# A mixer and MoE layer in fp32 on one Trainium2 core: bias tiles through copied rows, value projection in two contraction halves, two ScalarE instructions moved

## The chip, the cores and the metric

The kernel runs on one core of one Trainium2 chip. The metric is the device time of one execution in microseconds. The time before is the median of three runs. All times below are microseconds from the start of the profiled span unless they say otherwise.

## What is computed

One layer of a hybrid encoder on x (1024 tokens, 1024 channels), all in fp32. Cut to what matters:

```python
h = layer_norm(x) * (1.0 + scale) + shift          # scale, shift from silu(c) @ ada_w + ada_b
proj = h @ w_in                                    # qa, ka, va, qb, kb, vb, gl
bias = bias_table[rel_bucket(kp[None, :] - qp[:, None])]   # depends on key position - query position only
oa = diff_attention(qa, ka, va, ...)               # 4 heads, two softmax maps each, + bias, block-causal
ob = swa_sinks(qb, kb, vb, ...)                    # 8 heads, a window of 128 keys, + bias, a sink logit per head
merged = g[:, :, 0] * (oa @ w_branch_a) + g[:, :, 1] * (ob @ w_branch_b)   # g = sigmoid(gl)
y = merged @ w_out
x = layer_norm(ALPHA * x + gate * y, ln_g, ln_b)
# router: scores = sigmoid(ht @ router_w), best of 4 groups, top 2 of its 4 experts
y = moe(h, ...)                                    # 16 experts, silu(x @ w1) * (x @ w3) @ w2
out = layer_norm(ALPHA * x + gate * y, ln_g, ln_b)
```

The bias of branch A for query p of a 128-row block and key column j is the table entry number (j - p) plus a constant. So the tile `biasA` (128 x 4 heads x 1024) has the same 1,151 values of a head in every row, each row shifted by one against the one above. `biasB` (128 x 8 heads x 256) is made in the same way.

## The kernel before

The program is written per engine, with semaphores by hand; each engine runs its list in order. fp32 products are made as three fp32r matmuls (`split_product`, L1463 to L1467): high by high, low by high, high by low parts. Each operand is split by a ScalarE cast (`WH <- WR`, L750) and a VectorE subtraction (`WL`, L988).

**Projection.** The weight columns are cut into 17 chunks of 1 MB (`chunks`): two of keys A (`ka`), two of values A (`va`), two of queries A (`qa`), one of keys and values B (`kv`), two of queries B (`qb`), eight of gate logits (`gl`). Chunk `ci` uses buffer `ci % 2`. SP loads it with `load_chunk(ci)` (L490), which first waits with `used(sp, ci - 2)` until TensorE has done the chunk that had the buffer. ScalarE casts it in `high(ci)`, VectorE subtracts in `low(ci)`; both are called behind the last group of chunk `ci - 2`. TensorE works through `groups`, four per chunk: group `g` fills PSUM bank `g % 8` and first waits until group `g - 8` has been evicted, by ScalarE (L789) or VectorE (L1024) in turn. `proj_mm` counts finished groups, `proj_a` and `proj_v` evictions. A `va` chunk holds all 8 contraction slices of 256 value columns; a group makes two token tiles of 128 x 256 with h transposed (`hTh`, `hTl`) as the stationary operand, 48 matmuls of 256 columns. In all other chunks the weights are stationary and the matmuls are 512 columns wide.

**Bias.** A small matmul makes the table by distance (`btab`, 12 heads x 1152). SP stores it to `bias_d` in DRAM and loads it back skewed (`skewA`, `skewB`, L509 and L510): row p begins at entry p, 3 MB in all. That is the mirror image of the wanted tile, as the shift can only be upward in one access pattern, so behind chunk 1 TensorE multiplies it by the exchange matrix `flip` in 12 groups (`fl`, L1496) of one plain fp32 matmul (two records each in the profile), and ScalarE and VectorE evict them into `biasA` and `biasB`. GpSimd then writes the mask into both (L649, L652). VectorE adds the bias to the logits in the attention stage, which begins behind the projection.

**Behind the attention.** For each of 8 token tiles: output product (48 matmuls, `WOH`/`WOL`), residual and two layer norms on VectorE (`post_v` counts them) with two Sqrt on ScalarE (L873, L875), ScalarE's scaling of X (L877), the transposes of h on TensorE (L1690) and their eviction (L881), then the router product of the tile (`route_rows`, L1659) into a bank as four partial sums, which ScalarE copies to `part` (`part_take`, L869) and TensorE adds up (`route_sum`, L1666). When all tiles are done ScalarE makes the scores with a Sigmoid (L885), VectorE ranks them, and the expert loop begins (L893, L1341, L1465 to L1467, L1748 on), the last third of the span.

Of the kernel before, what the change touches and what calls it, by code (L numbers as in the profile page):

```python
# [10 lines left out]
F32 = mybir.dt.float32  # L11
# [7 lines left out]
P = 128  # L19
D = 1024  # L20
S = 1024
NT = S // P
# [20 lines left out]
def mixer_moe_kernel(nc, x, c, ada_w, ada_b, w_in, lam, subln_w, sinks, w_a, w_b, w_out,  # L43
# [8 lines left out]
    with ctx:  # L52
# [6 lines left out]
        bias_d = nc.dram_tensor("bias_by_distance", [12, TAB], F32)  # L59
        mod_d = nc.dram_tensor("ada_mod", [12, BANK], F32)  # L60
# [55 lines left out]
        flip = at("flip", 200, [P, P])  # L116
        skewA = at("skewA", 104, [P, H_A, S])
        skewB = at("skewB", 136, [P, H_B, 256])
# [222 lines left out]
        for ci in range(NPC):  # L341
            kind, i = chunks[ci]
            for q in range(4):
                k2 = ("kb" if q < 2 else "vb") if kind == "kv" else kind
                eng_ = "a" if kind == "gl" or len(groups) % 2 else "v"
                groups.append((ci, k2, 4 * i + q if kind != "kv" else q % 2, eng_))
            if ci == 1:

                FLIP0 = len(groups)
                groups += [(ci, "fl", q, "va"[q % 2]) for q in range(12)]  # L350
            if ci == 8:

                groups += [(ci, "vt", 0, "v"), (ci, "vt", 1, "a")]
# [4 lines left out]
        LAST = [max(g for g in range(NGRP) if groups[g][0] == ci) for ci in range(NPC)]  # L358

        def used(eng, ci):  # L360

            if ci < NPC:
                eng.wait_ge(proj_mm, LAST[ci] + 1)
            else:
                eng.wait_ge(merge_mm, 8 * (ci - NPC + 1))
# [5 lines left out]
        def chunk_src(ci):  # L371

            kind, i = chunks[ci]
            if kind == "br":
                lo_ = WR[ci % 2][:, :].rearrange("p (g k n) -> p g k n", g=2, k=4)
                c0 = i * 256
                return [(lo_[:, 0], wa_rows[:, :, c0:c0 + 256])] + [
                    (lo_[64 * j:64 * j + 64, 1], wb_rows[j][:, :, c0:c0 + 256]) for j in range(2)]
            v = WR[ci % 2][:, :].rearrange("p (k n) -> p k n", k=NK)
# [35 lines left out]
        def proj_dst(g):  # L415

            _, kind, q, _ = groups[g]
            if kind == "va":
                return Va[:, 2 * (q % 4):2 * (q % 4) + 2, (q // 4) * 256:(q // 4) * 256 + 256], 1.0
# [11 lines left out]
            if kind == "fl":  # L431
                return flip_group(q)[1], 1.0
# [19 lines left out]

        def flip_group(g):

            if g < 8:
                return (skewA[:, g // 2, (g % 2) * 512:(g % 2) * 512 + 512], biasA[:, g // 2, (g % 2) * 512:(g % 2) * 512 + 512])
            g -= 8
            return (skewB[:, 2 * g:2 * g + 2, :].rearrange("p h n -> p (h n)"),
                    biasB[:, 2 * g:2 * g + 2, :].rearrange("p h n -> p (h n)"))
# [14 lines left out]
        def _(sp):  # L474
# [34 lines left out]
            sp.dma_start(skewA[:, :, :], bass.AP(bias_d, 0, [[1, P], [TAB, H_A], [1, S]])).then_inc(btab_in, 16)  # L509
            sp.dma_start(skewB[:, :, :], bass.AP(bias_d, H_A * TAB + 768, [[1, P], [TAB, H_B], [1, 256]])).then_inc(btab_in, 16)  # L510
            sp.wait_ge(ada_ev, 1)
            load_adab(sp, 1)
            for ci in range(2, NPC + 2):
                load_chunk(ci)
            used(sp, NPC - 1)
# [129 lines left out]
        def _(pool):  # L645
            nc.gpsimd.memset(eps1[:, :], EPS).then_inc(eps_set, 1)
            for g in range(FLIP0 + 10, FLIP0 + 12):
                pool.wait_ge(proj_a if groups[g][3] == "a" else proj_v, taken(g))
# [77 lines left out]
        def _(act):  # L726
            act.dma_start(cc[:, :], c.rearrange("a (k p) -> p (a k)", p=P)).then_inc(c_in, 16)
            for dst, src in [(relb[:, :], rel_bias), (onehot[:, :], onehot_h), (flip[:, :], flip_h),
                             (lamb[:, :, :], bass.AP(lam.tensor, 0, [[0, P], [64, 4], [1, 64]])),
                             (sinkc[:, :], bass.AP(sinks.tensor, 0, [[0, P], [1, H_B]])),  # L730
                             (subc[:, :], subln_w.rearrange("a (p o) -> p (a o)", o=1))]:
                act.dma_start(dst, src).then_inc(small_in, 16)
# [40 lines left out]
            for g, (ci, kind, q, eng_) in enumerate(groups):  # L773
                if eng_ == "a":
                    act.wait_ge(proj_mm, g + 1)
                    if kind == "gl":
                        d, hf = q // 2, q % 2
                        n = d * 2 + hf
                        if n >= 2:
                            act.wait_ge(gst_out[n % 2], 16 * (n // 2))  # L780
                        nc.scalar.activation(gst[:, n % 2, :], bank(g % 8), ACT.Sigmoid).then_inc(proj_a, 1)  # L781
                        act.wait_ge(proj_a, taken(g))
                        act.dma_start(gate_d[d, hf], gst[:, n % 2, :]).then_inc(gst_out[n % 2], 16)
                    else:
                        dst, scale = proj_dst(g)
                        src = bank(g % 8)
                        if kind == "va":
                            src = src.rearrange("p (t n) -> p t n", t=2)
                        nc.scalar.activation(dst, src, ACT.Copy, scale=scale).then_inc(proj_a, 1)  # L789
                if g == LAST[ci] and ci < NPC - 1:  # L790
                    high(ci + 2)

# [78 lines left out]
            for t in range(NT):  # L871
                act.wait_ge(post_v, POST * t + 6)
                nc.scalar.activation(rstd[:, 0:1], rstd[:, 0:1], ACT.Sqrt).then_inc(post_a, 1)  # L873
                act.wait_ge(post_v, POST * t + 13)
# [3 lines left out]
                if t >= 1:  # L878
                    part_take(t - 1)
                act.wait_ge(h2T_mm, t + 1)  # L880
                nc.scalar.copy(h2T[:, :, :].rearrange("p k q -> p (k q)"), bank(4, BANK, 2)).then_inc(h2T_ev, 1)  # L881

            part_take(NT - 1)
# [46 lines left out]
        def _(dve):  # L930
# [80 lines left out]
            dve.wait_ge(small_in, 96)  # L1011
# [5 lines left out]
            for g, (ci, kind, q, eng_) in enumerate(groups):  # L1017
                if eng_ == "v":
                    dst, scale = proj_dst(g)
                    src = bank(g % 8)  # L1020
                    if kind == "va":
                        src = src.rearrange("p (t n) -> p t n", t=2)
                    dve.wait_ge(proj_mm, g + 1)
                    v.tensor_scalar(dst, src, scale, None, ALU.mult).then_inc(proj_v, 1)  # L1024
                if g == LAST[ci] and ci < NPC - 1:
                    low(ci + 2)

            dve.wait_ge(mask_set, 4)
            for u in range(32 + 1):
                if u == 6:  # L1030
                    low(NPC + 1)
                if u < 32:
                    h, i = u // NT, u % NT
                    n = P * (i + 1)
                    for m in range(2):
# [3 lines left out]
                        if u == 0:  # L1039
                            dve.wait_ge(proj_mm, NGRP)  # L1040
# [377 lines left out]
        def _(pe):  # L1418
# [38 lines left out]
            pe.wait_ge(small_in, 96)  # L1457
# [15 lines left out]
            for k in range(NK):  # L1473
# [3 lines left out]
                for g in range(4):  # L1477
# [3 lines left out]
                    if k == NK - 1:  # L1481
                        last.then_inc(proj_mm, 1)
            for g, (ci, kind, q, eng_) in enumerate(groups):
                if ci == 0:
                    continue
                if groups[g - 1][0] != ci:
# [3 lines left out]
                if g >= 8:  # L1490
                    pe.wait_ge(proj_a if groups[g - 8][3] == "a" else proj_v, taken(g - 8))
                out_ = bank(g % 8)
                if kind == "fl":
                    if q == 0:
                        pe.wait_ge(btab_in, 32)
                    mm(out_, flip[:, :], flip_group(q)[0], start=True, stop=True).then_inc(proj_mm, 1)  # L1496
                    continue
                if kind == "vt":
# [8 lines left out]
                    continue  # L1507
                wh = WH[ci % 2][:, :].rearrange("p (k n) -> p k n", k=NK)
                wl = WL[ci % 2][:, :].rearrange("p (k n) -> p k n", k=NK)
                if kind == "va":  # L1510
                    for t in range(2):
                        rows = slice((2 * (q % 4) + t) * P, (2 * (q % 4) + t + 1) * P)
                        for k in range(NK):
                            last = split_product(out_[:, t * 256:(t + 1) * 256], hTh[:, k, rows], hTl[:, k, rows], wh[:, k, :],
                                                 wl[:, k, :], k == 0, k == NK - 1)
                    last.then_inc(proj_mm, 1)
                    continue
# [290 lines left out]
```

## Time and profile before

| | |
|---|---|
| median of three runs | 1428.81 us (1424.56 to 1432.2) |
| profiled execution, its own time | 1430.67 us |
| its span | 1428.8 us |
| TensorE busy | 89% |
| VectorE busy | 64% |
| ScalarE busy | 47% |
| mean granted TensorE clock | 0.951 of full speed |

The span runs from the first to the last instruction of the profiled execution. Busy shares are means over stages that have different limits; a row of the trace gives the start, the duration, the engine, the line of the kernel and the tiles. The matmul durations are modelled and overlap, so the step from one start to the next is the rate. The granted clock is the share of TensorE's full clock of 2.4 GHz that it was allowed.

### The profile page before, as it was taken

The numbers are of one execution on the slowest core, as the hardware profiler recorded it, in microseconds if no ns is written. First come the engines' busy times: TensorE is split into PE (matmuls) and PEld (weight loads), VectorE is DVE, ScalarE is ACT, GpSimd is POOL, SyncE is SP. The second block draws the span as 40 slices with busy tenths as digits, with TensorE's granted clock in tenths as the row PEclk, the third lists the DMA queues.
The fourth block names the chain that finished last, engine by engine and source line by source line (L and its number), as shares of the span: only waits on it lengthen the run. The fifth ranks groups of instructions, "written<-read, shape, count | busy, mean of one in ns | idle before, by whom it ended". The sixth has DMA issues, their size and how long they took to land.

```text
span 1428.8 us, 19296 instructions
## 1 busy us (share of the span) xinstructions
PE 1276.8 (89%) x6504; PEld 1018.2 (71%) x6504; DVE 918.6 (64%) x1395; ACT 676.7 (47%) x1063; POOL 221.1 (15%) x146
## 2 busy tenths in 40 slices
PE   4899999999996988999999963999999999999960
PEld 2579888888884556777877852777777777777750
DVE  5521121110014665656768887999999999999968
ACT  3521111122125676871121221677777777777743
POOL 0000000000000000000000001244443434544420
PEclk9799999999998999999999985999999999999985
DMA  9321112133235441002453357969992739367335
GB/s 360 121 80 57 60 30 59 58 105 103 81 111 177 178 184 60 2 31 83 125 188 130 132 206 276 355 211 373 373 367 60 235 75 371 79 197 255 81 77 215
DMA packets 105342, 225.72 MB, mean 158 GB/s; under 512 B 15764, under 2 KB 37524, under 8 KB 103240
## 3 DMA queue, kind: packets, MB, share of 16 engines
q1 hardware_dynamic: 91144, 188.20, 36.8%
q0 software_dynamic: 7632, 27.79, 8.3%
q10 hardware_dynamic: 6512, 9.01, 1.8%
q8 instruction: 35, 0.57, 0.2%
q14 instruction: 19, 0.16, 0.0%
HBM read 189.78 MB, written 35.20 MB: 157 GB/s over the span
## 4 chain that ended last, share of the span: by engine, by line
PE 84%; DVE 9%; DMA 3%; issue 2%; ACT 1%; SPq 0%; DVEq 0%; ACTq 0%; POOLq 0%
PE ps L1465 19%; PE ps L1467 19%; PE ps L1466 19%; PE ps L1748 4%; PE ps L1749 3%; PE ps L1752 3%; PE ps L1548 3%; DMA A<-in_ada_w_dram 2%; PE ps L1613 2%; PE ps L1573 2%; PE ps L1428 1%; DVE sig L1369 1%; PE ps L1533 1%; PE ps L1599 1%; PE ps L1738 1%
## 5 line engine op out<-in xcount | busy, mean ns | idle before, releaser
L893 ACT CAST RH<-EXP 128x1024 fp32r x312 | 328.1, 1053 | 127.4 <-PE ps L1467 60.7
L1341 DVE TENSOR_TENSOR RL<-EXP,RH 128x1024 fp32r<-128x1024 f32 x312 | 365.1, 1217 | 1.3 <-ACT RH L893 1.1
L988 DVE TENSOR_TENSOR WL<-WR,WH 128x2048 fp32r<-128x2048 f32 x20 | 45.8, 2291 | 236.3 <-ACT WH L750 236.3
L1465 PE MATMUL ps<-hTh,WH 128*128 128x512 f32 x480 | 188.2, 392 | 0.0
L1467 PE MATMUL ps<-hTl,WH 128*128 128x512 f32 x480 | 187.8, 391 | 0.0
L1466 PE MATMUL ps<-hTh,WL 128*128 128x512 f32 x480 | 187.8, 391 | 0.0
L1465 PE MATMUL ps<-RH,xTh 128*128 128x512 f32 x416 | 163.9, 394 | 4.2 <-DVE RL L1341 4.2
L1467 PE MATMUL ps<-RL,xTh 128*128 128x512 f32 x416 | 162.8, 391 | 0.0
L1466 PE MATMUL ps<-RH,xTl 128*128 128x512 f32 x416 | 162.5, 391 | 0.0
L665 POOL COPY idx_c<-idx_u 128x1 uint32<-128x1 uint32 x1 | 0.4, 363 | 773.4 <-DVE idx_u L1300 773.4
L1465 PEld LDWEIGHTS ps<-hTh,WH 128*128 128x128 f32 x480 | 90.8, 189 | 20.1 <-issue 1.3
L1466 PEld LDWEIGHTS ps<-hTh,WL 128*128 128x128 f32 x480 | 90.9, 189 | 18.9
L1467 PEld LDWEIGHTS ps<-hTl,WH 128*128 128x128 f32 x480 | 90.7, 189 | 18.8
L750 ACT CAST WH<-WR 128x2048 fp32r<-128x2048 f32 x20 | 38.2, 1908 | 131.5 <-DMA WR<-in_w_in_dram 76.0
L705 POOL COPY idx_sc<-idx_s 128x1 uint32 (+1 forms) x25 | 75.7, 3028 | 145.1 <-DVE ysb L1355 145.1
L1465 PEld LDWEIGHTS ps<-RH,xTh 128*128 128x128 f32 x416 | 78.5, 189 | 24.8 <-DVE RL L1341 9.4
L1467 PEld LDWEIGHTS ps<-RL,xTh 128*128 128x128 f32 x416 | 78.4, 188 | 16.7
L1466 PEld LDWEIGHTS ps<-RH,xTl 128*128 128x128 f32 x416 | 78.6, 189 | 15.5
L1748 PE MATMUL ps<-RH,hhTh 128*128 128x512 f32 x208 | 84.0, 404 | 0.7
L1749 PE MATMUL ps<-RL,hhTh 128*128 128x512 f32 x208 | 81.5, 392 | 0.0
L1041 DVE CUSTOM_DVE_ANT_0 L<-ps,biasA 128x128 f32<-128x128 f32 (+7 forms) x64 | 45.9, 755 | 44.3 <-PE ps L1548 44.2
L781 ACT ACTIVATE gst<-ps 128x512 f32<-128x512 f32 x32 | 19.1, 596 | 98.4 <-PE ps L1467 98.4
(313 smaller groups left out, 2337.4 us busy)
## 6 DMA issues: line engine op xcount, KB each, us to landing
EXP<-in_exp_w_dram SPq DMA_DIRECT2D x45, 2048.0 KB, 13.0
A<-in_ada_w_dram SPq DMA_DIRECT2D x8, 2048.0 KB, 14.2
WR<-in_w_in_dram SPq DMA_DIRECT2D x14, 1024.0 KB, 5.4
gates<-gst ACTq DMA_DIRECT2D x32, 256.0 KB, 2.0
A<-in_ada_w_dram SPq DMA_DIRECT2D x8, 1024.0 KB, 8.4
gin<-gates SPq DMA_DIRECT2D x32, 256.0 KB, 2.9
xs<-in_x_dram SPq DMA_DIRECT2D x4, 1024.0 KB, 10.2
WOR<-in_w_out_dram SPq DMA_DIRECT2D x2, 2048.0 KB, 7.7
```

What stands on the lines that cost most here:

```text
L705: nc.gpsimd.tensor_copy(idx_sc[:, :], idx_s[:, c:c + 1] if first else idx_s[:, bass.ds(c, 1)]).then_inc(wpool, 1)
L893: nc.scalar.copy(RH[ch % 4][:, :], EXP[:, bass.ds(off + ch * 1024, 1024)]).then_inc(chunk_hi, 1)
L988: v.tensor_tensor(WL[ci % 2][:, :], WR[ci % 2][:, :], WH[ci % 2][:, :].bitcast(F32), ALU.subtract).then_inc(w_lo, 1)
L1041: v.tensor_tensor_reduce(L[:, u % 3, m, 0:n], bank(2 * m, n), biasA[:, h, S - n:S], -1.0, BIG, ALU.add, ALU.min, nmA[:, u, m:m + 1]).then_ ...
L1341: v.tensor_tensor(RL[ch % 4][:, :], EXP[:, bass.ds(off + ch * 1024, 1024)], RH[ch % 4][:, :].bitcast(F32), ALU.subtract).then_inc(chunk_lo, 1)
L1465: mm(out_, lh, rh, start=first, stop=False)
L1466: mm(out_, ll, rh, start=False, stop=False)
L1467: return mm(out_, lh, rl, start=False, stop=last)
L1548: last = mm(ps[:, 2 * m * BANK + c0:2 * m * BANK + c0 + w], Qa[rows, h, i * P:(i + 1) * P], Ka[rows, h, c0:c0 + w], start=True, stop=True)
L1748: mm(bank(5 + n), hhTh[:, k, :], RH[k][:, cols], start=(k == 0), stop=False)
L1749: mm(bank(5 + n), hhTh[:, k, :], RL[k][:, cols], start=False, stop=False)
L1752: last = mm(bank(5 + n), hhTl[:, k, :], RH[k][:, n * BANK:(n + 1) * BANK], start=False, stop=(k == 3))
```

## The change

- The skewed loads, the `flip` matrix and the 12 flip groups go. SP instead copies the table inside DRAM, behind the load of chunk 4: each head's row 128 times, into `rowsA_d` (4 x 128 x 1152) and `rowsB_d` (8 x 128 x 384). Behind chunk 6 it waits for both copies and loads `biasA` and `biasB` with a row step one element shorter than the row, so that row p begins p entries earlier. GpSimd's mask waits for these loads.
- The two value chunks are cut by the contraction, not by columns: chunk 2 holds slices 0 to 3 of all 512 value columns, chunk 3 slices 4 to 7. TensorE makes the first half of all eight token tiles into eight banks (`va_half(0, t)`), then the second half tile by tile (`va_half(1, t)`); a group is then one token tile of 128 x 512, in matmuls of 512 columns. `proj_mm` counts one more for the end of the first half (`done`, `VA0`). Chunk 2 has no groups of its own, so `high(4)` and `low(4)` are called directly behind `high(3)` and `low(3)`.
- In the post-norm loop ScalarE calls `part_take(t - 1)` behind the first Sqrt of tile t and no longer behind the scaling of X; and in front of the last `part_take` it does a Sigmoid of one column, which brings the load of the Sigmoid table there.

```diff
-        skewA = at("skewA", 104, [P, H_A, S])
-        skewB = at("skewB", 136, [P, H_B, 256])
+        rowsA_d = nc.dram_tensor("bias_rows_a", [H_A, P, TAB], F32)
+        rowsB_d = nc.dram_tensor("bias_rows_b", [H_B, P, 384], F32)
...
             if ci == 1:
-
-                FLIP0 = len(groups)
-                groups += [(ci, "fl", q, "va"[q % 2]) for q in range(12)]
+            if ci == 3:
+                VA0 = len(groups)
+                groups += [(ci, "va", t, "va"[t % 2]) for t in range(NT)]
...
+        def done(g):
+
+            return g + 1 + (g >= VA0)
...
-                eng.wait_ge(proj_mm, LAST[ci] + 1)
+                eng.wait_ge(proj_mm, VA0 + 1 if ci == 2 else done(LAST[ci]))
...
             sp.wait_ge(btab_out, 16)
-            sp.dma_start(skewA[:, :, :], bass.AP(bias_d, 0, [[1, P], [TAB, H_A], [1, S]])).then_inc(btab_in, 16)
-            sp.dma_start(skewB[:, :, :], bass.AP(bias_d, H_A * TAB + 768, [[1, P], [TAB, H_B], [1, 256]])).then_inc(btab_in, 16)
             sp.wait_ge(ada_ev, 1)
             load_adab(sp, 1)
             for ci in range(2, NPC + 2):
                 load_chunk(ci)
+                if ci == 4:
+                    sp.dma_start(rowsA_d.ap(), bass.AP(bias_d, 0, [[TAB, H_A], [0, P], [1, TAB]])).then_inc(btab_out, 16)
+                    sp.dma_start(rowsB_d.ap(), bass.AP(bias_d, H_A * TAB + 768, [[TAB, H_B], [0, P], [1, 384]])).then_inc(btab_out, 16)
+                if ci == 6:
+                    sp.wait_ge(btab_out, 48)
+                    sp.dma_start(biasA[:, :, :], bass.AP(rowsA_d, P - 1, [[TAB - 1, P], [P * TAB, H_A], [1, S]])).then_inc(btab_in, 16)
+                    sp.dma_start(biasB[:, :, :], bass.AP(rowsB_d, P - 1, [[383, P], [P * 384, H_B], [1, 256]])).then_inc(btab_in, 16)
...
                 if g == LAST[ci] and ci < NPC - 1:
                     high(ci + 2)
+                    if ci == 1:
+                        high(4)
...
             for t in range(NT):
                 act.wait_ge(post_v, POST * t + 6)
                 nc.scalar.activation(rstd[:, 0:1], rstd[:, 0:1], ACT.Sqrt).then_inc(post_a, 1)
+                if t >= 1:
+                    part_take(t - 1)
...
                 nc.scalar.activation(X2[:, t, :], X2[:, t, :], ACT.Copy, scale=ALPHA).then_inc(x2_scaled, 1)
-                if t >= 1:
-                    part_take(t - 1)
...
+            nc.scalar.activation(warm[:, 3:4], ident[:, 0:1], ACT.Sigmoid)
             part_take(NT - 1)
...
+            def va_half(f, t):
+
+                wh_ = WH[f][:, :].rearrange("p (k n) -> p k n", k=4)
+                wl_ = WL[f][:, :].rearrange("p (k n) -> p k n", k=4)
+                rows_ = slice(t * P, (t + 1) * P)
+                for k in range(4 * f, 4 * f + 4):
+                    last = split_product(bank((VA0 + t) % 8), hTh[:, k, rows_], hTl[:, k, rows_], wh_[:, k % 4, :],
+                                         wl_[:, k % 4, :], k == 0, k == NK - 1)
+                if f or t == NT - 1:
+                    last.then_inc(proj_mm, 1)
...
+                if g == VA0:
+                    pe.wait_ge(w_lo, 3)
+                    for t in range(NT):
+                        h = VA0 + t - 8
+                        pe.wait_ge(proj_a if groups[h][3] == "a" else proj_v, taken(h))
+                        va_half(0, t)
```

## Rows read from the trace of the kernel before

**Rows 1.** Busy time by stretch: PE, PEld, DVE, ACT, POOL, PEclk, DMA share, GB/s.

```profile
95.00:150.00 55.00, 55.00 (x398) 49.23 (x397) 11.31 (x12) 9.78 (x12) 2.61 (x5) 1.00 0.12 39
```

**Rows 2.** Chain that ended last, 90 to 110 us: start, duration, what.

```profile
95.33 10.30 PE ps L1496 x24
```

**Rows 3.** TensorE in order of time: start, duration, line, out<-in, shape.

```profile
95.17 7.03 PE L1496 MATMUL ps<-skewA,flip 128*128 128x512 f32 x16
...
105.58 0.28 PE L1466 MATMUL ps<-WH,hTl 128*128 128x256 f32 x1
...
151.54 0.40 PE L1465 MATMUL ps<-hTh,WH 128*128 128x512 f32 x1
...
173.33 0.39 PE L1465 MATMUL ps<-hTh,WH 128*128 128x512 f32 x1
```

**Rows 4.** VectorE and ScalarE in order of time, chunk 2 and chunk 5.

```profile
82.40 2.29 DVE L988 TENSOR_TENSOR WL<-WR,WH 128x2048 fp32r<-128x2048 f32 x1 [8.78 <-ACT WH L750]
...
156.82 1.91 ACT L750 CAST WH<-WR 128x2048 fp32r<-128x2048 f32 x1 [4.48 <-DMA WR<-in_w_in_dram]
158.76 2.29 DVE L988 TENSOR_TENSOR WL<-WR,WH 128x2048 fp32r<-128x2048 f32 x1 [12.09 <-ACT WH L750]
```

**Rows 5.** DMA packets, MB, share of 16 engines, in eight stretches (listed below).

```profile
DMA packets 1040, 1.05 MB, mean 157 GB/s; under 512 B 16, under 2 KB 1040, under 8 KB 1040
q1 hardware_dynamic: 1040, 1.05, 48.1%
...
DMA packets 24, 0.06 MB, mean 28 GB/s; under 512 B 12, under 2 KB 12, under 8 KB 24
...
DMA packets 8, 0.01 MB, mean 3 GB/s; under 512 B 4, under 2 KB 4, under 8 KB 8
...
q1 hardware_dynamic: 530, 2.04, 102.4%
...
q1 hardware_dynamic: 1430, 2.90, 100.7%
...
q0 software_dynamic: 7344, 26.74, 22.9%
...
q10 hardware_dynamic: 6512, 9.01, 1.8%
...
skewB<-bias_by_distance SPq DMA_DIRECT2D x1, 1024.0 KB, 11.4
```

The stretches in order: the load of chunk 3 (105.3 to 112 us, two lines), the store of the table (62.81 to 64.78), a store of modulation rows (558.7 to 561.1), loads of 4 KB rows (445 to 450; 31 of its packets are under 512 B), loads of 2 KB rows (845 to 853; 19 under 512 B), the expert loop (896 to 1400), the whole span (ScalarE's queue), and the landing of skewB in us.

**Rows 6.** All engines in order of time, the last tile and the router's scores.

```profile
852.29 1.28 DVE L1191 SCALAR_TENSOR_TENSOR h<-h,rstd,sh 128x1024 f32<-128x1024 f32 x1
...
853.36 0.61 PE L1666 MATMUL ps<-fold,part 128*128 128x16 f32 x2 [8.52 <-ACT part L869]
...
853.81 1.95 PE L1690 MATMUL ps<-ident,h 128*128 128x128 f32 x8
...
855.79 1.01 ACT L881 COPY h2T<-ps 128x1024 f32<-128x1024 f32 x1 [2.48 <-PE ps L1690]
...
858.00 0.27 ACT L869 COPY part<-ps 128x128 f32<-128x128 f32 x1 [1.20 <-PE ps L1659]
...
858.28 1.28 ACT L885 ACT_TABLE_LOAD   x1
...
858.32 0.61 PE L1666 MATMUL ps<-fold,part 128*128 128x16 f32 x2 [0.38 <-ACT part L869]
859.58 0.28 ACT L885 ACTIVATE sco<-ps 128x128 f32<-128x128 f32 x1
```

**Rows 7.** The same in a steady tile (784.4 to 790.7 us).

```profile
784.46 0.64 PE L1659 MATMUL ps<-h2T,rwz 128*32 128x128 f32 x16
...
786.86 0.20 ACT L875 ACTIVATE rstd<-rstd 128x1 f32<-128x1 f32 x1 [4.26 <-DVE rstd L1183]
...
789.03 0.25 ACT L869 COPY part<-ps 128x128 f32<-128x128 f32 x1
...
790.66 0.29 PE L1666 MATMUL ps<-fold,part 128*128 128x16 f32 x2
```

More of the change, by code:

```diff
@@ L115, in mixer_moe_kernel @@
         xTr = at("xTr", 40, [P, NK, S])
-        flip = at("flip", 200, [P, P])
-        skewA = at("skewA", 104, [P, H_A, S])
-        skewB = at("skewB", 136, [P, H_B, 256])
         hraw = at("hraw", 120, [P, 2, S])
@@ L344, in mixer_moe_kernel @@
                 k2 = ("kb" if q < 2 else "vb") if kind == "kv" else kind
+                if kind == "va":
+                    continue
                 eng_ = "a" if kind == "gl" or len(groups) % 2 else "v"
                 groups.append((ci, k2, 4 * i + q if kind != "kv" else q % 2, eng_))
-            if ci == 1:
-                FLIP0 = len(groups)
-                groups += [(ci, "fl", q, "va"[q % 2]) for q in range(12)]
+            if ci == 3:
+                VA0 = len(groups)
+                groups += [(ci, "va", t, "va"[t % 2]) for t in range(NT)]
             if ci == 8:
@@ L356, in mixer_moe_kernel @@
         NAG = NGRP - NVG
-        LAST = [max(g for g in range(NGRP) if groups[g][0] == ci) for ci in range(NPC)]
+        LAST = {ci: max(g for g in range(NGRP) if groups[g][0] == ci) for ci in range(NPC) if ci != 2}
+        def done(g):
+            return g + 1 + (g >= VA0)
         def used(eng, ci):
             if ci < NPC:
-                eng.wait_ge(proj_mm, LAST[ci] + 1)
+                eng.wait_ge(proj_mm, VA0 + 1 if ci == 2 else done(LAST[ci]))
             else:
@@ L378, in chunk_src @@
                     (lo_[64 * j:64 * j + 64, 1], wb_rows[j][:, :, c0:c0 + 256]) for j in range(2)]
+            if kind == "va":
+                v = WR[ci % 2][:, :].rearrange("p (k n) -> p k n", k=4)
+                return [(v[:, :, :], w_rows[:, 4 * i:4 * i + 4, COL_V:COL_V + VA])]
             v = WR[ci % 2][:, :].rearrange("p (k n) -> p k n", k=NK)
@@ L418, in proj_dst @@
             if kind == "va":
-                return Va[:, 2 * (q % 4):2 * (q % 4) + 2, (q // 4) * 256:(q // 4) * 256 + 256], 1.0
+                return Va[:, q, :], 1.0
             cols = slice((q % 2) * 512, (q % 2) * 512 + 512)
@@ L430, in proj_dst @@
                 return vbT[:, cols], 1.0
-            if kind == "fl":
-                return flip_group(q)[1], 1.0
             if kind == "vt":
@@ L451, in split_by @@
             return k + 1 + k // 2 + 1
[L453 to L459, printed above, removed]
         block = ctx.enter_context(nc.Block())
@@ L646, in _ @@
             nc.gpsimd.memset(eps1[:, :], EPS).then_inc(eps_set, 1)
-            for g in range(FLIP0 + 10, FLIP0 + 12):
-                pool.wait_ge(proj_a if groups[g][3] == "a" else proj_v, taken(g))
+            pool.wait_ge(btab_in, 32)
             nc.gpsimd.memset(biasA[0:64, :, S - 64:S], NEG).then_inc(mask_set, 1)
@@ L727, in _ @@
             act.dma_start(cc[:, :], c.rearrange("a (k p) -> p (a k)", p=P)).then_inc(c_in, 16)
-            for dst, src in [(relb[:, :], rel_bias), (onehot[:, :], onehot_h), (flip[:, :], flip_h),
+            for dst, src in [(relb[:, :], rel_bias), (onehot[:, :], onehot_h),
                              (lamb[:, :, :], bass.AP(lam.tensor, 0, [[0, P], [64, 4], [1, 64]])),
@@ L774, in _ @@
                 if eng_ == "a":
-                    act.wait_ge(proj_mm, g + 1)
+                    act.wait_ge(proj_mm, done(g))
                     if kind == "gl":
@@ L786, in _ @@
                         src = bank(g % 8)
-                        if kind == "va":
-                            src = src.rearrange("p (t n) -> p t n", t=2)
                         nc.scalar.activation(dst, src, ACT.Copy, scale=scale).then_inc(proj_a, 1)
@@ L1010, in _ @@
             low(1)
-            dve.wait_ge(small_in, 96)
+            dve.wait_ge(small_in, 80)
             v.tensor_tensor(lamb[:, 0:3:2, :], lamb[:, 0:3:2, :], lamb[:, 1:4:2, :], ALU.mult).then_inc(lam_v, 1)
@@ L1020, in _ @@
                     src = bank(g % 8)
-                    if kind == "va":
-                        src = src.rearrange("p (t n) -> p t n", t=2)
-                    dve.wait_ge(proj_mm, g + 1)
+                    dve.wait_ge(proj_mm, done(g))
                     v.tensor_scalar(dst, src, scale, None, ALU.mult).then_inc(proj_v, 1)
@@ L1026, in _ @@
                     low(ci + 2)
+                    if ci == 1:
+                        low(4)
             dve.wait_ge(mask_set, 4)
@@ L1039, in _ @@
                         if u == 0:
-                            dve.wait_ge(proj_mm, NGRP)
+                            dve.wait_ge(proj_mm, done(NGRP - 1))
                         v.tensor_tensor_reduce(L[:, u % 3, m, 0:n], bank(2 * m, n), biasA[:, h, S - n:S], -1.0, BIG,
@@ L1456, in _ @@
             pe.wait_ge(xt_raw["v"], 4)
-            pe.wait_ge(small_in, 96)
+            pe.wait_ge(small_in, 80)
             for g in range(3):
@@ L1489, in _ @@
                         pe.wait_ge(btab_ev, 3)
-                if g >= 8:
+                if g >= 8 and kind != "va":
                     pe.wait_ge(proj_a if groups[g - 8][3] == "a" else proj_v, taken(g - 8))
                 out_ = bank(g % 8)
[L1493 to L1497, printed above, removed]
                 if kind == "vt":
@@ L1507, in _ @@
                     continue
+                if kind == "va":
+                    va_half(1, q)
+                    continue
                 wh = WH[ci % 2][:, :].rearrange("p (k n) -> p k n", k=NK)
                 wl = WL[ci % 2][:, :].rearrange("p (k n) -> p k n", k=NK)
[L1510 to L1517, printed above, removed]
                 c0 = {"kb": 0, "vb": P}.get(kind, (q // 2 % 2) * P)
```

## The prediction

> **What bounds the kernel now.** I read the busy time of the edited stretch first, then the chain that ended last, then the time order of TensorE, ScalarE and VectorE around the edited places, and last the DMA counts. In the 55 us that the change edits TensorE is busy for 55.00 us,  a granted clock of 1.00, its upper level of 2.4 GHz [rows 1]. From 95 us to the end of the projection whatever is taken from TensorE's instruction stream is taken from the span, if the weight chunks keep up. In the chain the 24 records of the 12 flip matmuls are one link of 10.30 us [rows 2]; nothing waits inside it. The last tile of the post-norm stage and the router behind it are the other edited place, and there the chain goes from engine to engine [rows 6].
>
> **Part 1, the flips and the value projection.** The flips start at 95.17 us; the second narrow value matmul starts at 105.58, so the first stands at 105.46 with the same step of 0.12 us; chunk 4 starts at 151.54 [rows 3]. Today's 384 value matmuls (2 chunks x 8 tiles x 8 slices x 3 products, 256 columns each) thus take 151.54 - 105.46 = 46.1 us, 0.12 us each. Afterwards there are 192, each 512 columns wide. Chunk 4's products are as wide: 96 of them take 173.33 - 151.54 = 21.79 us when the first of chunk 5 is counted at 173.33, 0.227 us each [rows 3]. So the values take 43.6 us. That hT and not W is the stationary operand should not alter the step: today's narrow ones have hT stationary too, and run without gaps.
>
> The values can start at 95.17, as chunk 2's low half is ready at 82.40 + 2.29 = 84.7 [rows 4] and every bank it opens is taken long before. Chunk 4 then starts at 95.17 + 43.6 = 138.8 instead of 151.5: **12.8 us gained** (10.3 of it the flips, 2.5 the width). If the width brought nothing it would be 10.3.
>
> **Part 2, waits that the order of the halves adds.** Half 0 runs from 95.2 to 117.0, half 1 to 138.8. A weight chunk needs 156.82 - 151.54 = 5.3 us from the end of the chunk whose buffer it takes to its cast, and 158.76 + 2.29 - 156.82 = 4.2 us for cast and subtraction [rows 3, 4]: 9.5 us. Chunk 3 follows the end of chunk 1: ready at 104.7, due at 117.0. Chunk 4 follows half 0: ready at 126.5, due at 138.8. ScalarE and VectorE now stand in the cast of chunk 4 until then, and behind them are the eight value evictions; the first is due when chunk 4 opens bank 0 at 138.8, so 12 us are left for eight. I cost this at nothing. Without that cover each late microsecond would be one of TensorE's.
>
> **Part 3, the bias through DRAM.** The two skewed loads go from their old place, where nothing waited for them, and two DRAM-to-DRAM copies come in behind chunk 4's load, then a wait on SP, then two loads of the same 3 MB. The loads need at most 11.4 us by today's skewB [rows 5], are issued at about 160.6 with chunk 6 and are due only at attention, more than 200 us later; SP's next duty is chunk 7 at 182. Nothing. POOL's memsets move from 106 to 175 us and are needed as late.
>
> The copies are the risk, because chunk 5 stands behind them on SP's queue. They write 4 x 128 x 4608 B and 8 x 128 x 1536 B, 3.9 MB. How many engines do they get? A DMA writes one completion record per engine that it uses: chunk 3's load has 16 small packets beside 1024 of data, the table store from 12 partitions has 12 beside 12, the store of modulation rows from 4 partitions has 4 beside 4 [rows 5]. The count follows the outermost size (16 divides 128, then 12, then 4). The copies' outermost sizes are 4 and 8, so I take 4 and 8 engines: 128 rows of 4608 B on each of four engines and 128 rows of 1536 B on each of eight. I let the eight include the four; if they don't, the second copy costs nothing. The Trainium skill, DMA: Bandwidth & Descriptors (Why a DMA increments its semaphore by 16 and not by 1; Rules for kernel authors), has the same: the engines are the largest number up to 16 that divides the slowest dimension, the lowest-numbered ones, and a small outermost dimension confines the whole DMA. By that rule alone the two copies share four engines and chunk 5 queues behind both; the completion counts agree with its first half, and no row here shows which engines they are.
>
> Price of a row on one engine, from shares of 16 engines: 1 KB 0.481 x 16 x 6.7 us / 1024 = 50 ns; 2 KB 1.007 x 16 x 8 / 1411 = 91 ns; 4 KB 1.024 x 16 x 5 / 499 = 164 ns [rows 5]. Going on in line, 4608 B cost 182 ns and 1536 B 71 ns: 128 x 0.182 + 128 x 0.071 = 32.4 us on the four engines. Those rows are loads; the stores on ScalarE's queue run at 9.01 MB / (0.018 x 16 x 1428.8 us) = 21.9 GB/s per engine, about as a 2 KB load [rows 5]. A copy with both ends in DRAM isn't in the trace. Lower bound: 32.4 us (or 3.9 MB over 16 engines, 10 us, if the count rule doesn't hold). Upper bound: the software queue, gathers and accumulating scatters, 26.74 MB / (0.229 x 16 x 504 us) = 14.5 GB/s [rows 5], which makes 787 KB per engine 54.3 us. I take 32.4, as both plain ends taken singly run near it.
>
> Chunk 4's own data passes first, until about 117.0 + 4.5. The copies end at 121.5 + 32.4 = 153.9; chunk 5's 64 rows of 1 KB on these engines at 157.1; 0.8 us to the cast, 4.2 to the low half: 162.1. TensorE is through chunk 4 at 138.8 + 21.8 = 160.6: a **stall of 1.5 us**. At 54.3 us it is 23.4 us; on 16 engines, or with disjoint ones, nothing. The chunks behind regain their slack, as they wait for nothing but the chunk two before.
>
> **Part 4, the moved copy.** Now ScalarE copies the router's partial sums behind the second Sqrt and the scaled X. In the steady tiles this already comes in time (789.03 for a TensorE use at 790.66), so nothing is gained; in the new place the router rows are done at 784.46 + 0.64 = 785.1 and the second Sqrt is due at 786.86 [rows 7], so 1.5 us of margin remain and nothing is lost. Only at tile 7 is TensorE idle: its sum for tile 6 waits for ScalarE's copy and starts at 853.36, 8.52 us after TensorE's last work, and the transposes of h start behind it at 853.81; h itself is ready at 852.29 + 1.28 = 853.57 [rows 6]. **Gain 0.1 us** (0 to 0.2).
>
> **Part 5, the Sigmoid table.** The load of 1.28 us at 858.28 overlaps the router's last sum, which the logits need anyway: 0.61 us from 858.32, ready at 858.93, while the Sigmoid starts at 859.58 [rows 6]. At most 0.6 us can be had. The new place is behind the h2T copy, which ends at 856.80; 1.28 of load and 0.20 of the dummy activation reach 858.28, 0.28 later than the copy starts now. **Gain 0.6 - 0.3 = 0.3 us**. The Trainium skill, ScalarE: Activation LUTs (What ACT_TABLE_LOAD costs), adds a drain of about 1.38 us to a load of 1.283 us; with it the dummy would end 1.4 us later and this part lose 1.1 us. The trace agrees with the load, but the activation starts 0.02 us behind it, so I leave the drain out.
>
> The flip matrix's DMA (64 KB) goes, and two semaphore counts with it; both waits were long met. Nothing.
>
> **Sum.** 12.8 - 1.5 + 0.1 + 0.3 = 11.7 us. The profiled execution took 1430.67 us (span 1428.8, about 1.9 us around it), so its like would take 1419.0. It lies 1.9 us above the median of the three runs, 1428.81; from that, 1417.1. I forecast 1418.
>
> **Rivals.**
> Slow copies (the other side). If DRAM to DRAM runs at the software queue's rate, chunk 5 stalls TensorE for 23.4 us: 1430.7 - 13.2 + 23.4 = 1440.9, slower. It breaks even when the copies take 44 us, 17.9 GB/s per engine; beyond 37 us the gain is under 0.5%. For it: a copy burdens DRAM at both ends, as the software queue's scatters do. Against: each plain direction by itself has over 20 GB/s per engine. Chance 0.10, and 0.12 for a rate in between that leaves 0 to 7 us of gain (about 1427).
> Wide or disjoint copies. 16 engines, or others than chunk 5 needs last: no stall, 13.2 us gained, 1417.5 (1415.6 from the median). Chance 0.22. It can't be told from the forecast by the time.
> The width brings nothing, or half 1 waits for something that I have missed: 10.3 - 1.5 + 0.4 = 9.2 us, 1421.5. Chance 0.06. For it only that no 512-wide matmul with this stationary is in this stage.
> Forecast, a stall of 0.5 to 5 us: 0.50.
>
> **How the numbers follow.** Repeats of this kernel differ by some 4 us either way, so 0.5%, 7.1 us, is what counts as a change. The forecast, the wide copies and most of the third are beyond it: 0.50 + 0.22 + 0.04, less a tenth for the spread and what is unseen, 0.70 faster. The rate in between and the rest: 0.19 the same. Slow copies: 0.11. The likeliest case by itself spans 1413 to 1422; with the in-between case the range is 1411 to 1430.
>
> **What would show it.** TensorE's records run from chunk 1 straight into wide value matmuls at 95.2; chunk 4 starts near 138.8; a gap of 1 to 2 us opens before chunk 5, with VectorE's subtraction as releaser and ScalarE's cast waiting for DMA; the copies' packets show some 4 engines busy (a quarter share) for 32 us from 121 us; POOL's memsets come near 175; the last transposes start 0.1 us behind the last h; the Sigmoid follows the sum at once. A gap over 13 us before chunk 5 makes the prediction wrong, as would narrow steps above 0.23 us in the values.

## Result and the profile after

The changed kernel takes 1414.57 us (median of four, 1412.58 to 1416.46); the kernel before took 1429.07 beside it (four, 1424.56 to 1432.2). The ratio is 0.9907, 95% interval 0.9884 to 0.9929: 13 to 14 us faster, beyond the 0.5% that count as a change. The forecast was 1418. Its sum of 11.7 us stands against 13.3 by the ratio (0.0093 x 1429.07).

The profiled execution took 1412.58 us, span 1410.7. That is 18.1 us under the span before, more than the ratio says. Where they lie (before | after, us):

| stretch | before | after | gained |
|---|---|---|---|
| to the first projection matmul | 48.89 | 48.15 | 0.74 |
| from there to chunk 4 | 102.65 | 89.66 | 12.99 |
| chunk 4 to the first attention score | 284.77 | 285.15 | -0.38 |
| first to last score | 121.8 | 118.1 | 3.7 |
| to the first residual | 195.58 | 194.6 | 1.0 |
| to the end of the last h | 99.89 | 99.87 | 0.0 |
| to the router's Sigmoid | 6.01 | 5.45 | 0.56 |
| to the first expert matmul, and to the end | 569.22 | 569.71 | -0.5 |

TensorE in order of time (start, duration, line, out<-in, shape), the rows that answer to [rows 3]: first value product, last one, first of chunk 4, last of chunk 4, first of chunk 5.

```profile
94.30 0.39 PE L1467 MATMUL ps<-WH,hTh 128*128 128x512 f32 x1
...
137.59 0.39 PE L1469 MATMUL ps<-WL,hTh 128*128 128x512 f32 x1
137.81 0.39 PE L1467 MATMUL ps<-hTh,WH 128*128 128x512 f32 x1
...
159.35 0.39 PE L1469 MATMUL ps<-hTl,WH 128*128 128x512 f32 x1
159.86 0.50 PE L1467 MATMUL ps<-hTh,WH 128*128 128x512 f32 x1
```

Values follow chunk 1 at once and take 137.81 - 94.30 = 43.51 us; flips and values took 151.54 - 95.17 = 56.37. The difference is 12.86 us. The step from the last product of chunk 4 to the first of chunk 5 is 0.51 instead of 0.23: the stall is 0.28 us. The busy time of the stretch, answering to [rows 1]; TensorE has no hole in it, at the same granted clock:

```profile
95.00:139.00 44.00, 44.00 (x196) 36.44 (x195) 7.17 (x6) 6.20 (x7) 0.00 (x0) 1.00 0.31 108
```

The chain that ended last, at the stall. The flips' link of [rows 2] is gone from it; in its place a load of 17.54 us stands, for a DMA that landed in 5.6 us in the median of its fourteen:

```profile
138.01 17.54 DMA WR<-in_w_in_dram
...
155.57 1.92 ACT WH L751
...
157.52 2.30 DVE WL L990
...
159.86 0.50 PE ps L1467
```

SyncE's queue (start, duration of the issue) shows chunk 4's load, the two copies, chunk 5, chunk 6 and the first bias load. Two issues stand: the second copy's for 11.78 us, and chunk 5's for 7.09, until 145.10:

```profile
116.25 0.37 SPq L487 DMA_DIRECT2D WR<-in_w_in_dram  x1
116.66 0.76 SPq L511 DMA_DIRECT2D bias_rows_a<-bias_by_distance  x1
117.46 11.78 SPq L512 DMA_DIRECT2D bias_rows_b<-bias_by_distance  x1
138.01 7.09 SPq L487 DMA_DIRECT2D WR<-in_w_in_dram  x1
...
159.77 0.37 SPq L487 DMA_DIRECT2D WR<-in_w_in_dram  x1
160.19 0.58 SPq L515 DMA_DIRECT2D biasA<-bias_rows_a  x1
```

DMA packets, MB and share of 16 engines, in 121 to 129 us (first copy alone), 130 to 138 (both), 143 to 146, and 150 to 155 (the copies' last rows, done at about 152.5, then chunk 5 on the last four engines); rows of the kind of [rows 5]:

```profile
q1 hardware_dynamic: 194, 0.83, 25.4%
...
q1 hardware_dynamic: 627, 1.49, 51.2%
...
q1 hardware_dynamic: 180, 0.32, 30.5%
...
q1 hardware_dynamic: 372, 0.43, 24.5%
```

A quarter, a half and a quarter of 16 engines: the first copy has four, the second eight, of which four are the first copy's: with eight others the middle window would show three quarters. POOL's masks wait until the bias loads have landed, 2 us from the 175 forecast:

```profile
173.05 0.31 POOL L650 MEMSET biasA<- 64x256 f32 x1 [172.24 <-DMA biasB<-bias_rows_b]
```

The last tile and the router, all engines in order of time, answering to [rows 6]:

```profile
834.26 1.28 DVE L1193 SCALAR_TENSOR_TENSOR h<-h,rstd,sh 128x1024 f32<-128x1024 f32 x1
...
835.61 1.97 PE L1699 MATMUL ps<-ident,h 128*128 128x128 f32 x8 [6.19 <-DVE h L1193]
...
837.61 1.01 ACT L882 COPY h2T<-ps 128x1024 f32<-128x1024 f32 x1 [2.48 <-PE ps L1699]
838.64 1.28 ACT L884 ACT_TABLE_LOAD   x1
...
839.93 0.20 ACT L884 ACTIVATE warm<-ident 128x1 f32<-128x1 f32 x1
840.04 0.25 ACT L870 COPY part<-ps 128x128 f32<-128x128 f32 x1
840.34 0.61 PE L1675 MATMUL ps<-fold,part 128*128 128x16 f32 x2 [0.58 <-ACT part L870]
840.99 0.28 ACT L887 ACTIVATE sco<-ps 128x128 f32<-128x128 f32 x1 [0.70 <-PE ps L1675]
```

The transposes start 0.07 us behind h, 0.24 before. The Sigmoid starts as the logits are there, 5.45 us behind h, 6.01 before. In a steady tile the moved copy comes 5.5 us ahead of its use (767.14 to 772.63 us), not 1.6 as in [rows 7]; neither is waited for.

### The profile page after: what moved, and what is told of

It is laid out like the page before. It is cut to its first block, busy times and chain, and to the rows that moved or that the text cites. A ratio compares the mean times of both kernels' runs of the same rounds, so it can differ in the third digit from the quotient of the medians.

```text
span 1410.7 us, 18852 instructions
## 1 busy us (share of the span) xinstructions
PE 1260.7 (89%) x6288; PEld 1000.5 (71%) x6288; DVE 914.2 (65%) x1389; ACT 674.1 (48%) x1058; POOL 223.8 (16%) x146
## 4 chain that ended last, share of the span: by engine, by line
PE 81%; DVE 10%; DMA 5%; issue 2%; ACT 2%; SPq 0%; DVEq 0%; ACTq 0%; POOLq 0%
PE ps L1467 19%; PE ps L1469 19%; PE ps L1468 19%; PE ps L1757 4%; PE ps L1758 3%; PE ps L1761 3%; PE ps L1557 3%; DMA A<-in_ada_w_dram 2%; PE ps L1622 2%; PE ps L1582 2%; DVE sig L1371 1%; PE ps L1430 1%; DMA WR<-in_w_in_dram 1%; PE ps L1747 1%; PE ps L1542 1%
## 6 DMA issues: line engine op xcount, KB each, us to landing
EXP<-in_exp_w_dram SPq DMA_DIRECT2D x45, 2048.0 KB, 13.3
```

## Experiments

All ratios are to the kernel before, run beside on the same chip: set 1 (median 1426.35 us of 17), set 2 (1428.57 of 17), set 3 (1427.56 of 17). Diffs are against the changed kernel where nothing else is said.

**The changed kernel again (after_again), set 1.** No edit.

> The changed kernel once more, as the yardstick of this set. Theory (TensorE's stream is what shrank): 12.8 us less between the start of the values and chunk 4, a stall under 1 us before chunk 5, 0.5 us less between the last h and the Sigmoid; in all 12.5 to 13.5 us less than before, ratio 0.991. Rival (part of the gain of the profiled runs is the clock that TensorE was granted in the attention stage): the executions scatter by 2 to 4 us together with their mean granted clock, at an unchanged program.

Measured: 0.9905 (0.9885 to 0.9924). Chunk 5's low half is done at 158.28 us and due at 158.56, so this time there is no stall; the first projection matmul to chunk 4 takes 89.29 us.

**The bias path alone (bias_only).** Before, with the copies and loads in place of the flips; values in two column halves.

```
-            if ci == 1:
-                groups += [(ci, "fl", q, "va"[q % 2]) for q in range(12)]
...
+                if ci == 4:
+                    sp.dma_start(rowsA_d.ap(), ...)
+                    sp.dma_start(rowsB_d.ap(), ...)
```

> The kernel before with the bias through copied rows alone; values in columns, ScalarE's list as before. Theory: the flips' 10.3 us go and nothing else; chunk 4 starts 10.3 us earlier, chunk 5 is due 163 us after the start and its low half is ready near 161, so no stall: 10.3 us less, ratio 0.993. Rival (the copies cost DMA time that delays a chunk): chunk 5 starts late and the gain is under 8 us.

Measured: 0.9928 (0.991 to 0.9945), 10.3 us. The first narrow value product and chunk 4's first:

```profile
94.94 0.28 PE L1454 MATMUL ps<-WH,hTh 128*128 128x256 f32 x1
...
141.02 0.40 PE L1454 MATMUL ps<-hTh,WH 128*128 128x512 f32 x1
```

46.08 us for the values, as before. The flips' 10.3 us come in full, and there is no stall. From the first projection matmul to chunk 4 it takes 92.44 us, 10.2 less than before.

**The contraction halves alone (halves_only).** Before, with flips kept and the values as wide products.

```
+            if ci == 3:
+                VA0 = len(groups)
+                groups += [(ci, "va", t, "va"[t % 2]) for t in range(NT)]
```

> The kernel before with the values in two contraction halves alone; the flips stay. Theory: 192 wide matmuls at 0.227 us for 384 narrow ones at 0.120 us, 2.5 us less, ratio 0.998, no gap before chunks 3 or 4. Rival (casts and evictions that now stand behind the cast of chunk 4 delay a bank): a gap before chunk 4 eats the 2.5 us, ratio 1.000 or above.

Measured: 0.9983 (0.9969 to 0.9997), 2.4 us. The flips end in the first row, the second value product, and chunk 4's first:

```profile
100.94 3.60 PE L1525 MATMUL ps<-skewB,flip 128*128 128x512 f32 x8
...
104.61 0.40 PE L1478 MATMUL ps<-WH,hTl 128*128 128x512 f32 x1
...
147.91 0.39 PE L1477 MATMUL ps<-hTh,WH 128*128 128x512 f32 x1
```

147.91 - 104.61 and a step of 0.23 make 43.5 us, with hT or W stationary alike. The halves add no wait.

**Copies over all engines (wide_copies).** The row index outermost in the copies; the scratch is laid out likewise.

```
-bass.AP(bias_d, 0, [[TAB, H_A], [0, P], [1, TAB]])
+bass.AP(bias_d, 0, [[0, P], [TAB, H_A], [1, TAB]])
```

> The changed kernel with the 128 copies as the outermost size of both DRAM-to-DRAM copies, so that they use 16 engines. Theory: copies done in 9 to 12 us instead of 32, chunk 5 lands 5.4 us after its issue instead of 17, no stall; only 0.3 us less than the changed kernel, within its scatter. Rival (a copy inside DRAM is limited by DRAM, not by the engines that it gets): the copies still take over 20 us, and chunk 5 still lands late.

Measured: 0.9908 (0.9887 to 0.9929), the same as the changed kernel. The share of DMA from 114 to 134 us in slices of 0.5 us (tenths), and chunk 5's cast:

```profile
DMA  0489999999789599693989455994993992840000
...
140.79 1.91 ACT L751 CAST WH<-WR 128x2048 fp32r<-128x2048 f32 x1 [4.83 <-PE ps L1469]
```

Chunk 4's data and both copies are done shortly before 132 us. The copies alone take 14.4 us from their first packet (117.4) to their last (131.8), more than the 9 to 12 expected. Chunk 5 is cast 5.4 us after its issue. The row names TensorE as releaser, but the cast waits only for its load, which took 5.4 us from issue to landing, and for TensorE's end of chunk 3 at 135.16, so it was the load.
**The first copy twice (double_copy), set 2.** Doubles the suspected cost; both copies' results are waited for.

```
                     sp.dma_start(rowsA_d.ap(), ...)
+                    sp.dma_start(spare_d.ap(), ...)   # same source and shape
                     sp.dma_start(rowsB_d.ap(), ...)
...
-                    sp.wait_ge(btab_out, 48)
+                    sp.wait_ge(btab_out, 64)
```

> The changed kernel with the first copy (4 heads x 128 rows of 4608 B) made twice, the second time into a spare tensor that nobody reads. Theory (the copies confine themselves to four engines, and chunk 5 stands behind them there): 128 more rows at 0.18 us on each of the four, 23 us; chunk 5 starts 23 us later than it is due, and the kernel is 23 us slower than the changed one, ratio to before 1.007. Rival (the 17.5 us until chunk 5 landed were something else, and the copies are spread or hidden): less than 5 us slower.

Measured: 1441.04 us, 1.0092 (1.0077 to 1.0108): slower than before. SyncE's queue with chunk 5's load as the chain has it (from issue to landing), then TensorE around chunk 5, then the busy time behind it (the figure behind POOL's is the granted clock):

```profile
116.04 11.96 SPq L513 DMA_DIRECT2D bias_rows_spare<-bias_by_distance  x1
128.05 22.07 SPq L514 DMA_DIRECT2D bias_rows_b<-bias_by_distance  x1
150.16 15.62 SPq L488 DMA_DIRECT2D WR<-in_w_in_dram  x1
...
150.16 26.54 DMA WR<-in_w_in_dram
```

```profile
157.93 0.39 PE L1471 MATMUL ps<-hTl,WH 128*128 128x512 f32 x1
181.00 0.79 PE L1469 MATMUL ps<-hTh,WH 128*128 128x512 f32 x1 [22.69 <-DVE WL L992]
```

```profile
181.00:188.00 7.00, 7.00 (x18) 5.52 (x19) 3.35 (x3) 0.52 (x1) 0.50 (x2) 0.56 0.53 181
188.00:201.00 13.00, 13.00 (x59) 10.75 (x58) 1.14 (x2) 0.60 (x1) 2.12 (x4) 1.00 0.00 0
```

Chunk 5 is due at 158.16 and starts at 181.00, 22.8 us late, one copy's 128 rows of 178 ns. After 22.7 us of idleness TensorE starts at its lower level of 1.2 GHz: steps of 0.427 us up to 187.4, then 0.227, some 3 us more. From chunk 4 to the first score it takes 310.61 us, 25.9 more than in the repeat above. Chunk 5's load is issued only at 150.16, though its buffer was free 13.8 us earlier, when chunk 4 began, and the issue itself stands until 165.78. But its data lands at 176.70, another 10.9 us later, so what ends last is the four engines that the copies hold and not the issue. The changed kernel stands at the very edge of that wait. What the standing of the queue would cost by itself isn't shown.

**The copies on ScalarE's queue (act_queue).**

```
                     high(4)        # ScalarE, behind chunk 4's cast
+                    act.wait_ge(btab_out, 16)
+                    act.dma_start(rowsA_d.ap(), ...)
+                    act.dma_start(rowsB_d.ap(), ...)
```

> The changed kernel with both copies issued from ScalarE's queue, behind its cast of chunk 4, instead of SP's. Theory A (order within SP's queue holds chunk 5 back): with the copies on another queue chunk 5's packets start at once on 12 engines and share the other four; it lands 10 to 17 us after its issue, and ScalarE may stand in the issue of the second copy for some 10 us. Theory B (only the share of the four engines counts): 64 rows of 1 KB in turn with the copies' rows, 64 x 0.23 = 15 us, about as now. In both the time is within 2 us of the changed kernel; the packets between the issue and the landing tell A from B.

Measured: 0.991 (0.9895 to 0.9926). ScalarE's queue and stream; then the DMA queues from 138 to 142 us (q10 has the copies, q1 chunk 5):

```profile
122.67 8.63 ACTq L792 DMA_DIRECT2D bias_rows_b<-bias_by_distance  x1
131.35 1.64 ACT L785 ACTIVATE Va<-ps 128x512 f32<-128x512 f32 x3 [8.01 <-issue]
```

```profile
q10 hardware_dynamic: 304, 0.73, 46.3%
q1 hardware_dynamic: 347, 0.36, 35.3%
```

The issue of the second copy stands here too, 8.6 us, and holds three value evictions back to 131.35; they aren't due before chunk 4, so nothing waits. On a queue without copies chunk 5's issue takes 0.37 us and its data moves at once on the idle engines. In the changed kernel the issue stands from 138.01 to 145.10, and only the copies' quarter to third of the engines moves until about 145.5. Both end with the four engines that the copies hold: landed after 14.5 us, against 17.5, no stall, the same time.

**The tail alone (tail_only), and once more in set 3 (tail_repeat).** Before, with the sixth copy and the Sigmoid's dummy moved.

```
+                if t >= 1:
+                    part_take(t - 1)       # behind the second Sqrt
...
+            nc.scalar.activation(warm[:, 3:4], ident[:, 0:1], ACT.Sigmoid)
```

> The kernel before with the two moves on ScalarE alone. Theory: from the end of the last h to the start of the Sigmoid 5.45 us as in the changed kernel instead of 6.01, steady tiles unchanged at 12.8 us a tile; 0.5 us less in all, not to be told by the time. Rival (the copy in its new place makes the second Sqrt late): tiles longer than 12.81 us, and the kernel 1 us or more slower.

> The two moves on ScalarE alone, a second time. The first time gave 0.9979 [0.9969, 0.9989], 3.0 us, where the rows show 0.57 us. Theory (the rest was TensorE's granted clock in the attention stage, which differs from execution to execution whatever the program): ratio about 0.9996, within 0.998 to 1.001, with mean clocks of both kernels within 0.001. Rival (the moves bring 3 us by a way that I have missed): 0.998 again.

Measured: 0.9979 (0.9969 to 0.9989), then 0.9996 (0.9983 to 1.0008) for the same program. The tail itself is 0.55 us shorter both times (5.44 from h to the Sigmoid). The first result's further 2.4 us went with the granted clock: means of 0.9538 before and 0.9558 with the edit in set 2, 0.9545 and 0.9544 in set 3, and within the kernel before 0.001 of mean clock goes with 1.1 to 1.6 us. The 12 executions of either run weren't enough against that.

**Without the early table (no_early_table), one execution.**

```
-            nc.scalar.activation(warm[:, 3:4], ident[:, 0:1], ACT.Sigmoid)
```

> The changed kernel without the early one-column Sigmoid, so that the table is loaded in front of the scores as before; the moved copy stays. Theory: from the end of the last h to the Sigmoid 5.45 + 0.4 = 5.85 us, as the load (1.28 us) is hidden by 0.6 us of TensorE's sum either way and the early one costs 0.2 to 0.3 us. Rival (the moved copy brings all of the 0.56 us): 5.45 us.

Measured: 1414.13 us. The last h, the table load and the Sigmoid:

```profile
834.88 1.29 DVE L1192 SCALAR_TENSOR_TENSOR h<-h,rstd,sh 128x1024 f32<-128x1024 f32 x1
...
840.72 1.28 ACT L886 ACT_TABLE_LOAD   x1
842.01 0.28 ACT L886 ACTIVATE sco<-ps 128x128 f32<-128x128 f32 x1
```

5.84 us from the end of h to the Sigmoid, where 5.44 stand with it and 6.01 without either move: the table is worth 0.40, the copy 0.17. In both places the activation starts 0.01 us behind the 1.28 us load.

**Without both tail moves (no_tail_moves), and the changed kernel a third time (after_third), set 3.** The first puts `part_take` back behind the scaled X and drops the dummy.

> The changed kernel with ScalarE's list as before: the copy in its old place and no early Sigmoid. Theory: 0.6 us slower than the changed kernel, ratio to before 0.991; from the end of the last h to the Sigmoid 6.0 us. Rival (the moves bring 3 us): 0.993.

> The changed kernel as the yardstick of this set. Ratio 0.9905 as in the first set, with 0.9885 to 0.9925; the sum of the parts timed alone (10.3, 2.4 and 0.6 us) makes 13.3 us, 0.9907. Its attention stage, first to last score matmul, lasts 118 to 122 us, 118.1 and 120.2 in the two profiles so far.

Measured: 0.9909 (0.9892 to 0.9927) and 0.9911 (0.989 to 0.9932). From the end of h to the Sigmoid it takes 6.00 us without the moves, as in the kernel before. The half microsecond of the tail can't be seen in a time, only in the trace.

**The kernel before, profiled once more (before_look).** It asks whether attention's 121.8 us belong to the program.

> The kernel before, one more profile. Theory (clock by execution): the attention stage, first to last score matmul, lasts anything from 118 to 122 us, not necessarily the 121.8 of the first profile; all other stretches as in the first profile within 0.5 us, but the one before the projection and the one from the last score to the first residual, where 1 us either way was seen. Rival (the changed kernel's 118.1 is its own): 121.8 again.

Measured: 1428.63 us, first to last score 121.8 again. The first two stretches of 20 us of attention; the figure behind POOL's is the granted clock. First the kernel before, then the changed kernel, then its repeat:

```profile
433.90:453.90 20.00, 11.97 (x50) 6.43 (x51) 9.49 (x35) 9.80 (x31) 0.00 (x0) 0.66 0.86 302
453.90:473.90 20.00, 17.22 (x116) 11.62 (x115) 15.51 (x36) 15.09 (x40) 0.00 (x0) 0.91 0.24 85
```

```profile
423.00:443.00 20.00, 12.30 (x58) 6.41 (x60) 11.51 (x41) 12.50 (x35) 0.00 (x0) 0.74 0.85 302
443.00:463.00 20.00, 17.89 (x137) 12.29 (x137) 15.30 (x37) 14.99 (x47) 0.00 (x0) 1.00 0.29 106
```

```profile
421.50:441.50 20.00, 13.70 (x56) 7.39 (x58) 11.05 (x40) 11.30 (x32) 0.00 (x0) 0.66 0.86 302
441.50:461.50 20.00, 17.89 (x121) 12.10 (x120) 14.59 (x34) 15.04 (x44) 0.00 (x0) 0.91 0.29 106
```

The stretch of scores took 118.1, 120.1 and 117.4 us in the three profiles of the changed kernel, 120.6 in wide_copies, and 119.0 and 119.7 in the two of the tail alone, whose program is the kernel before up to there. In these the first 20 us are granted 0.66 where it is longest, and 0.74 or 0.83 where it is shortest. So the stretch varies by some 3 us within one program, and the 3.7 us of the first profile can't be counted as a gain of the change. That the kernel before showed 121.8 both times, at a granted 0.66 and 0.91 at which the repeat of the changed kernel took 120.1, stays open.

## Why the prediction came out

**Flips and values (12.8 us).** Right in both terms. Together 12.86 us; singly 10.3 by ratio and 10.2 in the trace for the flips, 2.4 for the width. The steps of 0.12 and 0.227 us held whichever operand is stationary.

**Waits of the halves (nothing).** Right: TensorE has no gap from 94.30 to the end of chunk 4, and halves_only has none either.

**Copies (a stall of 1.5 us).** Right about the engines and the order on them, too large in size. Four engines and eight, the four shared, as the forecast took it from the completion counts. The copies' last packet ended at about 152.5 us, 31.9 after the first began, against 32.4 in the forecast: rows of 4608 B took 178 ns instead of 182, of 1536 B 65 to 69 instead of 71. A copy from DRAM to DRAM ran at the price of a load. From the last data of chunk 5 to its cast passed 0.4 us, not 0.8. Together these leave a stall of 0.28 us in one profile and none in the two others. The forecast's likeliest case was a stall of 0.5 to 5 us, and its sign a gap of 1 to 2 us: neither came. By its time the result lies nearer to the rival of wide copies, 1415.6 to 1417.5 us, which has no stall; the shares of the engines tell the two apart, not the time. The rule that the forecast named beside it, the Trainium skill, DMA: Bandwidth & Descriptors (Why a DMA increments its semaphore by 16 and not by 1), the largest divisor up to 16 of the slowest dimension, the lowest-numbered engines: the quarter and half shares agree, and so does wide_copies, where the same bytes with 128 outermost take all 16. The numbers of the engines stand in no row here, only that the two copies share four.

**What the forecast left out of the copies.** Its text had chunk 5 wait for the four shared engines alone. In fact SyncE stood 11.8 us in the second copy's issue, until 129.2, and then 7.1 us in chunk 5's own, until 145.1, and the twelve other engines began on chunk 5 only behind that. It cost nothing because the first standing ended ahead of 138.0, when chunk 5's buffer came free, and behind the second the twelve engines were still done ahead of the four; in double_copy the two ended at 150.1 and 165.8. That the sum came out in spite of it is partly luck: the forecast had no term that would have told it.

**Bias loads and masks (nothing).** Right: masks at 173.05 us, attention at 423.

**Moved copy (0.1 us) and table (0.3).** 0.17 and 0.40; right to about a tenth. The drain of 1.38 us that the Trainium skill, ScalarE: Activation LUTs (What ACT_TABLE_LOAD costs), adds to a load did not show here either: with it the tail would have lost about 1.1 us, and it gained 0.4.

**The sum.** With the measured terms it is 10.3 + 2.4 + 0.56 - 0 to 0.28 = 13.0 to 13.3 us, ratio 0.9907 to 0.9909; three measurements gave 0.9907, 0.9905 and 0.9911. The forecast's 1418 was 3.4 us above the median of 1414.57. Some 1.3 of it is the stall and 0.2 the tail. Another 0.6 is its starting point, 1418 + 11.7 = 1429.7 against a median of 1429.07 for the kernel before. The rest is scatter: the medians differ by 14.5 us where the ratio gives 13.3.

**The rivals.** Slow copies fell (31.9 us, not 54.3), and the rate in between with them. The copies as written are not wide; made wide they bring nothing measurable more. Width without gain fell. The break-even that the slow rival named, copies of 44 us, is borne out in kind: with one more copy, 22.8 us longer, the kernel is 0.92% slower than before. The 3 us of lower clock behind such a wait weren't in its price.

## What to carry to other kernels

Read from the step between starts what a stage bound by TensorE would give back, then ask of everything the change puts on a DMA queue how many engines it holds and until when; the next load ends with the busiest of them. A copy that repeats rows is better given a large outermost size, which cost nothing here, while one more copy on four engines made a stall of 23 us. Don't take a difference between two profiles for a result: a stretch that the edit doesn't touch moved by 3.7 us.

## What the runs showed that was not expected

- **An issue can hold a queue.** The second copy's issue took 11.78 us on SyncE (11.96 and 22.07 in double_copy) and 8.63 on ScalarE, where 0.4 to 0.8 us are usual; with all 16 engines it took 0.58. Each time a copy confined to four engines was under way ahead of it. Why the issue stands was not tried.
- **The load behind such copies stands too, with most engines idle.** In one queue with them chunk 5's issue took 7.09 us (15.62 in double_copy) and its data moved from about 145.5; on another queue the issue took 0.37 us and the data moved at once.
- **The granted clock moves a kernel of this length.** The changed kernel ran 1409.16 us at a mean clock of 0.958 and 1416.77 at 0.951, the kernel before 1423.81 at 0.958 and 1431.34 at 0.952. The spread between executions of one program mostly goes with it; a result of 0.998 in one set was 1.000 in the next.
